# Between the first FFN and the mixer: norms on one engine, down products summed in PSUM, a new order of products

## The chip, the cores and the metric

The kernel runs on the 8 cores of one Trainium2 chip (two dies of four cores). Each core computes the decoder step for its own window of tokens, and no core waits for another. The metric is the device time of the slowest core in microseconds (us). Engines are named as in the profile: PE is TensorE (PEld its weight loads), DVE is VectorE, ACT is ScalarE, POOL is GpSimd, and SP issues the weight transfers.

## What is computed

The part of the reference that matters here is the first half-FFN and the input projection of the mixer behind it:

```python
def half_ffn(x, pre_g, post_g, w_gate, w_up, w_down):
    h = rmsnorm(x, pre_g)
    u = jax.nn.silu(h @ w_gate) * (h @ w_up)
    return x + 0.5 * rmsnorm(u @ w_down, post_g)

x = half_ffn(x, ...)                       # new x
h = rmsnorm(x, p['mix_pre_g'])             # the mixer's input norm
qa, ka, va, logf, qb, kb, vb, ga, gb = in_projection(h, p['w_in'], p['b_f'])
o_a = fox_prompt(qa, ka, va, logf)         # 8 heads, logits + c[t] - c[s], c = cumsum(logf)
```

Behind it come the dilated attention (12 heads in 3 groups), the gated merge and a second half-FFN over a core's own tokens. Everything is float32; each product is made of three matmuls on a high and a low part of both operands.

## The kernel before

**Data.** A core holds a window of 1024 tokens as columns (two halves of 512, four quarters of 256) and the model width of 1024 as 8 tiles of 128 rows. `acc` [128, 8, 1024] collects the down products and later holds the new x. `h` holds the normed input, high and low part. `xq[q]` is a quarter of x, 1024 KB.

**The order of work** is one list, `SCHEDULE`, written by hand in `schedule()` (L135 on). Each engine walks this list and issues what belongs to it for each step, so the order of two steps in the list is their order on every engine. A step `("ahead", s)` makes PE run product s at this place, while the other engines handle s where it stands itself. `plan()` gives each product a PSUM bank in turn (8 banks, later 2) and notes who last emptied the bank: PE waits for that in `pe_ready`.

**Weights** come in chunks of 128x1024 into a ring of three slots. ACT makes the high part (`act_split`, L618), DVE the low part (`dve_split`, L624). The split of chunk n is issued at the step behind the last product that uses chunk n-3 (`splits_at`); on ACT it also waits for that product. On both engines it stands in the queue, so what is in front of it delays it, and it delays what is behind it. Products of the second half load their chunk again ("again").

**The first FFN** makes for each tile f of the hidden width a gate product, `gate_scale` (DVE scales it, ACT applies silu), and an up product. At step `up1` POOL multiplies the silu output by the row of 1/rms (L1548), DVE makes u (L1907) from the product in PSUM, ACT its high part (L1667), DVE its low part (L1910). For the last two up products DVE makes that first multiplication itself (L1902). A pass of two f is followed by 8 down products for each half, which DVE adds to `acc` (L1919). The last pass is `LAST_DOWN` = 10, done one half after the other; its down products follow those of pass 9. At those of pass 10 ACT squares the finished tile of `acc` and scales it by the gain (L1676, L1677), and DVE adds up the squares in `sq_sum` (L1925).

**The norms.** `post_sum` q: PE sums squares over the 128 rows (L779), ACT takes the root (L787), DVE the reciprocal and two diagonal matrices (L806, L809). `post_row` q: PE turns these into a row over all partitions (L817), ACT copies it (L831), and `new_x` makes x for the quarter: DVE on tiles 0 to 4, POOL on tiles 5 to 7, each a multiplication (L845) and an addition (L849). `mix_high` q: ACT scales by the mixer's gain (L861) and makes the high part of h (L866), and `mix_low` makes the low part, again split between DVE and POOL (L871). `mix_square` q: ACT squares x (L877), POOL adds the 8 tiles to one (4, 2 and 1 tiles wide, L884 and L887). `mix_sum` and `mix_row` are as for the post norm. A product that reads a quarter of h waits in `wait_h` for both engines' low parts.

**The mixer's products** then run in this order on PE: key tile 0, value tile 0 (both for the first half), key 1, values 1 to 3, keys 2 and 3, the two forget products (L672 to L674, the second one "ahead" of its step), `mix_sum` 2 and 3, key 0's second half, query 0, values 4 to 7 (L2153 to L2155), and the scores of head 0 (L1053), which wait for the cumulated forget sums (`forget_sum` 0 to 3, a chain of ACT and DVE operations up to L1955) and for every bank to be empty. The 8 heads follow; the products left over fill the gaps between a head's parts (`fill`).

The x quarters 2 and 3 are loaded again by POOL (L1541) at the first down product of pass 10, second half.

Of the kernel before, what the change touches and what calls it, by code (L numbers as in the profile page):

```python
# [22 lines left out]
P = 128  # L23
D = 1024
KD = D // P
# [3 lines left out]
NT = 1024  # L29
# [105 lines left out]
def schedule():  # L135
# [13 lines left out]
    for i in range(last):  # L149
# [6 lines left out]
        if i:  # L156
# [3 lines left out]
    down = lambda i, half: [("down1", i, m, half) for m in range(KD)]  # L160
    wide = lambda half: [[(kind, f, half)] + ([("gate_scale", f, half)] if kind == "gate1" else [])
                         for f in (2 * last, 2 * last + 1) for kind in ("gate1", "up1")]
# [26 lines left out]
    s += [("scores", 0)] + ka(1)[1:] + [("recip", "a", 0), ("query", 1), ("query_split", 1)]  # L189
# [119 lines left out]
def plan():  # L309
# [3 lines left out]
    early = {}  # L313
    for step in SCHEDULE:
# [20 lines left out]
        bank = turn % (2 if narrow else 8)  # L335
        turn += 1
        if step not in early:
            emptied[who] += 1
        products[step] = Product(len(products), [chunk_no[n] for n in names], bank, who, emptied[who], user.get(bank))
# [72 lines left out]
def build(nc, A):  # L412
    ctx = ExitStack()
    with ctx:
# [40 lines left out]
        over_gate = Place(G0, G0 + 8 * HALF * 2)  # L455


        U1 = U0 + 16 * NT
        sq_sum, sq_tile = [None, None], [None, None]
        sq_sum[0] = Place(U1, U1 + 2 * NT)("sq_sum0", [P, HALF], F32)  # L460
        sq_tile[0] = [Place(U1 + at * NT, U1 + (at + 2) * NT)(f"sq_tile0{at}", [P, HALF], F32) for at in (4, 8)]
        sq_sum[1] = over_gate("sq_sum1", [P, HALF], F32)
        sq_tile[1] = [over_gate(f"sq_tile1{n}", [P, HALF], F32) for n in range(2)]
# [56 lines left out]
        def gate(n):  # L520
# [55 lines left out]
                     Place(QA0, pc.at)("prob_far1", [P, SPAN[2]], F32))  # L576
        ncum = pc("neg_cum", [P, NT], F32R)
# [87 lines left out]
        def pe_wide(pe, step, tiles, rhs, width, off=0):  # L665

            hi, lo = weights(step, width, off)
            out = None
            for n in range(tiles):
                r_hi, r_lo = rhs(n)  # L670
                out = bank_of(step, r_hi.shape[-1])
                pe.matmul(out, hi[:, n, :], r_hi, start=(n == 0), stop=False)  # L672
                pe.matmul(out, hi[:, n, :], r_lo, start=False, stop=False)  # L673
                last = pe.matmul(out, lo[:, n, :], r_hi, start=False, stop=(n == tiles - 1))  # L674
            last.then_inc(mm_done, 1)
# [24 lines left out]
        h_ready_pool, x_new_pool = S("h_ready_pool"), S("x_new_pool")  # L700
        DVE_TILES = 5
# [53 lines left out]
        def wait_h(eng, count, part=1):  # L755

            eng.wait_ge(h_ready, 2 * (count - 1) + part + 1 if count <= 4 else 4 + count)
            if count > 4:
                eng.wait_ge(h_ready_pool, count - 4)
# [4 lines left out]
        row_rinv, diag_done, post_normed_pool, mix_squares, mix_tree = (S(n) for n in (  # L764
            "row_rinv", "diagonals", "post_normed_pool", "mix_squares", "mix_tree"))
        x_kept = [S("x_kept0"), S("x_kept1")]

        def pe_row_sum(pe, step):
# [52 lines left out]
        def act_row(act, step):  # L821
            kind, q = step
            src = product(act, step, QUART)
            if kind == "post_row":
# [3 lines left out]
                if q >= 2:  # L828
                    act.wait_ge(x_new, q - 1)
                    act.wait_ge(x_new_pool, q - 1)  # L830
# [7 lines left out]
        def new_x(eng, step, tiles, normed_, done):  # L838

            q = step[1]  # L840
            n = tiles.stop - tiles.start
            eng.wait_ge(emptied["act"], PRODUCTS[step].empty)
            eng.wait_ge(post_scaled, KD * (q // 2 + 1))
            part = acc[:, tiles, quarter(q)]
            eng.tensor_tensor(part, part, rinv[:, q % 2:q % 2 + 1, :].broadcast_to([P, n, QUART]), ALU.mult  # L845
                              ).then_inc(normed_, 1)
            eng.wait_ge(normed_, q + 1)
            eng.wait_ge(xq_in[q], 16)
# [1477 lines left out]
```

## Time and profile before

| what | value |
|---|---|
| median of 3 runs | 1397.41 us (1397.21 to 1416.04) |
| the profiled execution's own time | 1401.97 us |
| span of its slowest core (core 2) | 1400.1 us |
| spans of the cores | 1377.9 to 1400.1 us |
| PE busy | 1298.6 us, 93% |
| DVE busy | 717.8 us, 51% |
| ACT busy | 481.0 us, 34% |
| POOL busy | 219.1 us, 16% |
| HBM traffic | 100 GB/s over the span |

The page gives busy time of each engine over the span; the trace behind it can be asked for a timeline of single instructions, for groups of equal instructions, and for stretches. A span is taken from the first to the last instruction of a core. The changed steps lie at about 690 to 960 us.

### The profile page before, as it was taken

To read this page: it belongs to the slowest core of one execution; us is meant where nothing else is said; L and a number is where in the kernel's file an instruction comes from. 1 tells how busy PE (TensorE), PEld (TensorE's weight loads), DVE (VectorE), ACT (ScalarE), POOL (GpSimd) and SP (SyncE) were. 2 spreads that over 40 slices of the span, in tenths; PEclk is the share of its full clock that TensorE was granted. 3 is DMA by queue.
4 is the path that set the end of the run, shared out by engine and by line. 5 is a ranking of instruction groups with operands and counts; after the bars stand their busy time and mean duration, and the time that the engine had idled before them with its cause. 6 is when DMAs were issued, how large, how long until landed. Compare 5 with 4: busy or idle time off the path is not lost. (4 is left out here: it accounts for less than half of the span.)

```text
span 1400.1 us, 17522 instructions; the slowest of 8 cores (1377.9 to 1400.1 us)
## 1 busy us (share of the span) xinstructions
PE 1298.6 (93%) x6886; PEld 1106.2 (79%) x6886; DVE 717.8 (51%) x1093; ACT 481.0 (34%) x847; POOL 219.1 (16%) x229
## 2 busy tenths in 40 slices
PE   5899999999999999999998678999997998978997
PEld 5688777777788888888886567688987786868997
DVE  6635252525243434434478755545343574567874
ACT  5321111111111121212255464433333353466773
POOL 0210100101101020100006551000003331210100
PEclk9999999999999999999999799899998785678999
DMA  7221233333212422101232332212035554455882
GB/s 211 51 60 46 52 71 64 78 57 68 64 61 55 111 68 83 61 31 60 75 91 61 121 67 79 83 48 69 22 109 173 171 153 165 136 165 190 280 270 75
DMA packets 45645, 138.42 MB, mean 99 GB/s; under 512 B 10219, under 2 KB 13965, under 8 KB 44595
## 3 DMA queue, kind: packets, MB, share of 16 engines
q1 hardware_dynamic: 31856, 113.27, 25.6%
q0 software_dynamic: 9152, 20.03, 7.2%
q10 hardware_dynamic: 4556, 3.99, 1.2%
q8 instruction: 56, 0.92, 0.3%
q14 instruction: 25, 0.20, 0.0%
HBM read 130.17 MB, written 9.75 MB: 100 GB/s over the span
## 5 line engine op out<-in xcount | busy, mean ns | idle before, releaser
L672 PE MATMUL ps<-h,w_hi 128*128 128x512 f32 (+2 forms) x832 | 328.6, 395 | 11.4 <-DVE w_lo L624 9.7
L624 DVE TENSOR_TENSOR w_lo<-w_raw,w_hi 128x1024 fp32r<-128x1024 f32 (+1 forms) x209 | 267.8, 1288 | 124.6 <-ACT w_hi L618 122.9
L673 PE MATMUL ps<-h,w_hi 128*128 128x512 f32 (+2 forms) x832 | 326.5, 392 | 0.0
L674 PE MATMUL ps<-h,w_lo 128*128 128x512 f32 (+2 forms) x832 | 324.5, 390 | 0.0
L618 ACT ACTIVATE w_hi<-w_raw 128x1024 fp32r<-128x1024 f32 (+1 forms) x209 | 215.6, 1041 | 195.5 <-PE ps L674 157.6
L672 PEld LDWEIGHTS ps<-h,w_hi 128*128 128x128 f32 x832 | 158.3, 190 | 49.8 <-DVE w_lo L624 10.6
L674 PEld LDWEIGHTS ps<-h,w_lo 128*128 128x128 f32 x832 | 158.2, 190 | 34.4
L673 PEld LDWEIGHTS ps<-h,w_hi 128*128 128x128 f32 x832 | 158.3, 190 | 33.4
L672 PE MATMUL ps<-u_hi,w_hi 128*128 128x512 f32 x352 | 138.3, 393 | 6.2 <-issue 3.3
L673 PE MATMUL ps<-u_lo,w_hi 128*128 128x512 f32 x352 | 137.5, 391 | 0.0
L674 PE MATMUL ps<-u_hi,w_lo 128*128 128x512 f32 x352 | 137.5, 391 | 0.0
L1919 DVE TENSOR_TENSOR acc<-acc,ps 128x512 f32<-128x512 f32 x160 | 105.6, 682 | 49.4 <-PE ps L674 48.6
L1548 POOL TENSOR_TENSOR gate_f<-gate_f,rinv_columns 128x512 f32<-128x512 f32 x42 | 54.4, 1296 | 487.1 <-ACT gate_f L1661 487.0
L1907 DVE TENSOR_TENSOR u_f<-ps,gate_f 128x512 f32<-128x512 f32 x44 | 30.4, 690 | 153.3 <-PE ps L674 95.8
L1667 ACT ACTIVATE u_hi<-u_f 128x512 fp32r<-128x512 f32 x44 | 27.8, 632 | 209.9 <-DVE u_f L1907 209.9
L1661 ACT ACTIVATE gate_f<-gate_f 128x512 f32<-128x512 f32 x44 | 27.8, 632 | 182.4 <-DVE gate_f L1888 182.4
L682 PE MATMUL ps<-h_own,w_hi 128*128 128x260 f32 x352 | 84.8, 343 | 4.3 <-DVE h_own L2061 4.3
L672 PEld LDWEIGHTS ps<-u_hi,w_hi 128*128 128x128 f32 x352 | 66.3, 188 | 23.7 <-issue 5.1
L2153 PE MATMUL ps<-w_hi,h 128*128 128x256 f32 (+1 forms) x264 | 78.4, 297 | 2.0 <-DVE w_lo L624 2.0
L684 PE MATMUL ps<-h_own,w_lo 128*128 128x130 f32 x352 | 79.8, 227 | 0.0
L1888 DVE TENSOR_TENSOR gate_f<-ps,rinv_columns 128x512 f32<-128x512 f32 x44 | 30.4, 690 | 94.0 <-PE ps L674 93.8
L674 PEld LDWEIGHTS ps<-u_hi,w_lo 128*128 128x128 f32 x352 | 66.4, 189 | 14.1
(332 smaller groups left out, 2095.8 us busy)
## 6 DMA issues: line engine op xcount, KB each, us to landing
w_raw<-w_chunks SPq DMA_DIRECT2D x201, 512.0 KB, 4.2
x_quarter<-x_t POOLq DMA_DIRECT2D x4, 1024.0 KB, 9.1
x_quarter<-x_t SPq DMA_DIRECT2D x3, 1024.0 KB, 16.4
bias_rows<-bias_row POOLq DMA_DIRECT2D x3, 1024.0 KB, 45.1
w_raw<-w_chunks SPq DMA_DIRECT2D x8, 384.0 KB, 4.6
bias<-bias_rows POOLq DMA_DIRECT2D x8, 256.0 KB
cache_rows<-cache_b ACTq DMA_DIRECT2D x4, 384.0 KB, 3.9
bias<-bias_rows POOLq DMA_DIRECT2D x8, 160.0 KB
```

Of the source, the lines that this page charges most:

```text
L618: act.activation(hi_of[at][:, 0:w], raw_of[raw][:, 0:w], ACT.Copy).then_inc(w_hi_done, 1)
L624: dve.tensor_tensor(lo_of[at][:, 0:w], raw_of[raw][:, 0:w], hi_of[at][:, 0:w].bitcast(F32), ALU.subtract).then_inc(w_lo_done, 1)
L672: pe.matmul(out, hi[:, n, :], r_hi, start=(n == 0), stop=False)
L673: pe.matmul(out, hi[:, n, :], r_lo, start=False, stop=False)
L674: last = pe.matmul(out, lo[:, n, :], r_hi, start=False, stop=(n == tiles - 1))
L682: pe.matmul(bank_of(step, 2 * NO).rearrange("p (a c) -> p a c", a=2), hi[:, n, :], both, start=(first and n == 0), stop=False)
L684: last = pe.matmul(bank_of(step, NO), lo[:, n, :], both[:, 0, :], start=False, stop=(end and n == tiles - 1))
L1548: pool.tensor_tensor(gate_f[:, n % 2, :], gate_f[:, n % 2, :], rinv_all[:, half * HALF:(half + 1) * HALF], ALU.mult).then_inc(gate_scaled, 1)
L1888: dve.tensor_tensor(gate_f[:, n % 2, :], src, rinv_all[:, half * HALF:(half + 1) * HALF], ALU.mult).then_inc(emptied["dve"], 1)
L1907: dve.tensor_tensor(u_f[:, n % 2, :], src, gate_f[:, n % 2, :], ALU.mult).then_inc(emptied["dve"], 1)
L1919: dve.tensor_tensor(acc[:, m, cs], acc[:, m, cs], src, ALU.add).then_inc(emptied["dve"], 1)
L2153: pe.matmul(out, h[:, k, 0, cs], hi_of[slot][:, at], start=(k == 0), stop=False)
```

## The change

1. `new_x`, `mix_low` and the adding of the squares (`mix_tree`) are steps of their own and run on DVE alone, over all 8 tiles; POOL has no part in them. POOL makes the multiplication at `up1` for all up products.
2. A down product of pass 9 and the one of pass 10 for the same tile and half are summed in the same PSUM bank. DVE adds the bank to `acc` once, at the product of pass 10. The two passes are interleaved in groups of four tiles.
3. `sq_sum` and three tiles of squares have one place for both halves; ACT waits for `post_sum` 1 before it uses them for the second half.
4. Order: `post_sum` 0 and 1 together before the first up product; key 0, then values 0 to 3, then keys 1, 2, 3; both forget products behind `mix_sum` 2 and 3, with `mix_row` 2 and 3 between them; key 1's second half and query 1 before the scores of head 0; key 2's second half and query 2 before head 0's parts. The fills of heads 0 to 3 hold correspondingly less.

```diff
-    s += sum(wide(0), []) + down(last - 1, 0) + down(last, 0)
-    g0, u0, g1, u1 = wide(1)
-    s += g0 + [("post_sum", 0)] + u0 + [("post_sum", 1), ("post_row", 0)] + g1 + [("post_row", 1), ("mix_high", 0)] + u1
-    first, second = down(last - 1, 1), down(last, 1)
+    down = lambda i, half, group: [("down1", i, m, half) for m in range(4 * group, 4 * group + 4)]
+    s += wide(0)
+    for group in range(2):
+        s += down(last - 1, 0, group) + down(last, 0, group)
+    g0, s0, u0, g1, s1, u1 = wide(1)
+    s += [g0, ("post_sum", 0), ("post_sum", 1), s0, u0, ("post_row", 0), ("new_x", 0), g1, s1]
+    s += [("post_row", 1), ("new_x", 1), ("mix_high", 0), u1] + down(last - 1, 1, 0) + [("mix_low", 0), ("mix_high", 1)]
+    first, second = down(last, 1, 0), down(last, 1, 1)
+    s += first[:2] + [("mix_low", 1), ("mix_square", 0)] + first[2:] + [("mix_square", 1), ("mix_tree", 0)]
+    s += down(last - 1, 1, 1) + [("mix_tree", 1)] + second
+    s += [("mix_sum", 0), ("mix_sum", 1)] + ahead(ka(0)[:1]) + [("post_sum", 2), ("post_sum", 3)]
+    s += [("mix_row", 0), ("mix_row", 1)] + ka(0)[:1] + va(0)[:1] + [("post_row", 2), ("new_x", 2)] + va(0)[1:2]
+    s += [("post_row", 3), ("mix_high", 2), ("new_x", 3)] + va(0)[2:4] + [("mix_high", 3), ("mix_low", 2)] + ka(1)[:1]
+    s += [("mix_low", 3), ("mix_square", 2)] + ka(2)[:1] + [("mix_square", 3), ("mix_tree", 2)] + ka(3)[:1]
+    s += [("mix_tree", 3), ("mix_sum", 2), ("mix_sum", 3), ("forget", 0), ("mix_row", 2), ("mix_row", 3), ("forget", 1)]
+    s += [("forget_sum", 0)] + ka(0)[1:] + [("query", 0), ("forget_sum", 1), ("query_split", 0)] + va(0)[4:5]
+    s += [("forget_sum", 2)] + va(0)[5:6] + [("forget_sum", 3)] + va(0)[6:] + ka(1)[1:] + [("query", 1)]
...
-    s += first[:4] + [("mix_high", 1), ("mix_square", 0)] + first[4:] + [("mix_square", 1)] + second
-    s += [("mix_sum", 0)] + ahead(ka(0)[:1]) + [("post_sum", 2), ("post_sum", 3), ("mix_sum", 1)] + ahead(va(0)[:1])
-    s += [("post_row", 2), ("mix_row", 0), ("mix_row", 1)] + ka(0)[:1] + va(0)[:1] + [("post_row", 3)] + ka(1)[:1]
-    s += [("mix_high", 2)] + va(0)[1:3] + [("mix_high", 3)] + va(0)[3:4] + [("mix_square", 2)] + ka(2)[:1]
-    s += [("mix_square", 3)] + ka(3)[:1] + [("forget", 0)] + ahead([("forget", 1)]) + [("mix_sum", 2), ("mix_sum", 3)]
-    s += ahead(ka(0)[1:]) + [("mix_row", 2), ("mix_row", 3), ("forget", 1), ("forget_sum", 0)] + ka(0)[1:]
-    s += [("query", 0), ("forget_sum", 1), ("query_split", 0)] + va(0)[4:5] + [("forget_sum", 2)] + va(0)[5:6]
-    s += [("forget_sum", 3)] + va(0)[6:]
...
-    fill[0], fill[1], fill[2] = ka(2)[1:] + qa(2), ka(3)[1:] + qa(3), va(1)[:4]
-    fill[3] = va(1)[4:]
+    fill[0], fill[1], fill[2], fill[3] = ka(3)[1:] + qa(3), va(1)[:3], va(1)[3:6], va(1)[6:]
...
-    s += [("scores", 0)] + ka(1)[1:] + [("recip", "a", 0), ("query", 1), ("query_split", 1)]
+    s += [("scores", 0), ("query_split", 1)] + ka(2)[1:] + [("recip", "a", 0), ("query", 2), ("query_split", 2)]
...
+        if step[:2] == ("down1", FFN_ITERS - 1):
+            bank, before = open_sum[step[2:]], None
+        else:
+            bank = turn % (2 if narrow else 8)
+            before = user.get(bank)
+            turn += 1
...
-                pe.matmul(out, hi[:, n, :], r_hi, start=(n == 0), stop=False)
+                pe.matmul(out, hi[:, n, :], r_hi, start=(first and n == 0), stop=False)
...
+        def dve_new_x(dve, q):
+            dve.wait_ge(emptied["act"], PRODUCTS["post_row", q].empty)
+            dve.wait_ge(post_scaled, KD * (q // 2 + 1))
+            part = acc[:, :, quarter(q)]
+            dve.tensor_tensor(part, part, rinv[:, q % 2:q % 2 + 1, :].broadcast_to([P, KD, QUART]), ALU.mult
+                              ).then_inc(post_normed, 1)
+            dve.wait_ge(post_normed, q + 1)
+            dve.wait_ge(xq_in[q], 16)
+            dve.tensor_tensor(part, part, xq[q][:, :, :], ALU.add).then_inc(x_new, 1)
...
-            pool.wait_ge(mix_squares, q + 1)
+            dve.wait_ge(mix_squares, q + 1)
...
-                elif kind == "up1" and NTH[step] < len(UPS) - 2:
+                elif kind == "up1":
...
-                    if m >= 3:
-                        act.wait_ge(post_sum, half * (KD - 1) + m - 2)
+                    if m >= 4:
+                        act.wait_ge(post_sum, half * (KD - 1) + m - 3)
+                    elif half:
+                        act.wait_ge(mm_done, PRODUCTS["post_sum", 1].n + 1)
...
-                    if n >= len(UPS) - 2:
-                        dve.wait_ge(gate_silu, n + 1)
-                        dve.tensor_tensor(gate_f[:, n % 2, :], gate_f[:, n % 2, :],
-                                          rinv_all[:, half * HALF:(half + 1) * HALF], ALU.mult).then_inc(gate_scaled, 1)
...
-                elif kind == "down1":
+                elif kind == "down1" and step[1] != LAST_DOWN - 1:
```

## Rows read from the trace of the kernel before

**Rows 1.** Busy time, granted clock and DMA of stretches, core 2 (start:end, length)

```profile
200.00:700.00 500.00, 499.33 (x2167) 404.26 (x2166) 200.92 (x262) 84.21 (x107) 50.80 (x43) 1.00 0.27 67
...
742.00:890.00 148.00, 114.86 (x560) 96.34 (x558) 92.65 (x107) 78.93 (x125) 61.63 (x35) 0.86 0.28 81
...
780.00:790.00 10.00, 5.59 (x26) 5.62 (x27) 8.33 (x19) 8.14 (x14) 0.00 (x0) 0.63 0.91 305
```

**Rows 2.** Timeline of PE, 742 to 891 us: start, us, then [idle before <-releaser]

```profile
742.74 0.39 PE L672 MATMUL ps<-u_hi,w_hi 128*128 128x512 f32 x1
...
755.22 0.77 PE L672 MATMUL ps<-u_hi,w_hi 128*128 128x512 f32 x1 [2.77 <-issue]
...
758.68 0.47 PE L672 MATMUL ps<-u_hi,w_hi 128*128 128x512 f32 x1 [0.57 <-issue]
...
766.87 0.47 PE L672 MATMUL ps<-u_hi,w_hi 128*128 128x512 f32 x1 [2.50 <-DVE w_lo L624]
...
784.41 1.84 PE L779 MATMUL ps<-ones,sq_sum 128*128 128x1 f32 x8 [5.83 <-DVE sq_sum L1925]
...
798.76 1.22 PE L817 MATMUL ps<-diagonals,ones 128*128 128x256 f32 x2 [4.81 <-DVE scaled_a L1969]
...
823.85 0.80 PE L672 MATMUL ps<-h,w_hi 128*128 128x512 f32 x1 [8.35 <-DVE w_lo L624]
...
876.59 0.76 PE L1053 MATMUL ps<-keys_a,q_a_hi 64*128 64x512 f32 x1 [8.31 <-DVE values_a L1994]
...
890.30 0.50 PE L1053 MATMUL ps<-keys_a,q_a_hi 64*128 64x512 f32 x1
```

**Rows 3.** Timeline of PE at full clock: 96 matmuls (four products) from first to last row

```profile
674.47 0.39 PE L672 MATMUL ps<-h,w_hi 128*128 128x512 f32 x1
...
696.69 0.40 PE L672 MATMUL ps<-u_hi,w_hi 128*128 128x512 f32 x1
```

**Rows 4.** Timeline of DVE: operations on two SBUF inputs, beside POOL and alone

```profile
736.45 3.11 DVE L845 TENSOR_TENSOR acc<-acc,rinv 128x1280 f32<-128x1280 f32 x1
...
752.10 2.29 DVE L1902 TENSOR_TENSOR gate_f<-gate_f,rinv_columns 128x512 f32<-128x512 f32 x1
...
793.54 1.49 DVE L845 TENSOR_TENSOR acc<-acc,rinv 128x1280 f32<-128x1280 f32 x1 [2.90 <-ACT rinv L831]
```

**Rows 5.** DVE groups by shape: count, busy us, mean ns

```profile
L738 DVE TENSOR_TENSOR acc<-acc 128x1024 f32<-128x1024 f32 x4 | 4.9, 1219 | 0.0
...
L871 DVE TENSOR_TENSOR h<-x_quarter,h 128x1280 fp32r<-128x1280 f32 x4 | 6.0, 1489 | 9.6 <-ACT h L866 9.6
```

**Rows 6.** Timeline of POOL: two larger of three adds of one quarter's squares

```profile
822.58 5.68 POOL L884 TENSOR_TENSOR acc<-acc 128x1024 f32<-128x1024 f32 x2
```

**Rows 7.** ACT: groups by shape, 690 to 900 us

```profile
L618 ACT ACTIVATE w_hi<-w_raw 128x1024 fp32r<-128x1024 f32 x27 | 28.0, 1047 | 16.7 <-PE ps L674 16.7
...
L877 ACT ACTIVATE acc<-acc 128x2048 f32<-128x2048 f32 x4 | 7.6, 1898 | 0.0
```

**Rows 8.** Timeline of ACT: mixer's gain and high part of one quarter

```profile
743.48 3.30 ACT L861 ACTIVATE x_quarter<-acc,gains_c 128x256 f32<-128x256 f32 x8
...
746.93 1.90 ACT L866 ACTIVATE h<-x_quarter 128x2048 fp32r<-128x2048 f32 x1
```

**Rows 9.** POOL's loads of x quarters 2 and 3 (L1541): us from issue to landing

```profile
DMA to landing us min/median/max: 6.7/8.6/10.6
```

**Rows 10.** Timeline of ACT behind the second forget product

```profile
857.26 0.72 ACT L1682 ACTIVATE lf_z<-lf_z,b_f_c 8x512 f32<-8x512 f32 x1 [1.40 <-DVE lf_z L1931]
...
862.07 0.31 ACT L1709 ACTIVATE k_out_f<-scaled_a 128x128 f32<-128x128 f32 x1
```

**Rows 11.** Timeline of DVE: second forget product emptied, and end of the forget sums

```profile
856.49 0.67 DVE L1931 TENSOR_TENSOR lf_z<-ps,rinv_columns 8x512 f32<-8x512 f32 x1
...
874.32 1.22 DVE L1955 TENSOR_TENSOR neg_cum<-lf_t,neg_cum 8x1024 fp32r<-8x1024 f32 x1 [0.73 <-ACT neg_cum L1699]
```

**Rows 12.** Timeline of PE in the heads: the wait in head 0

```profile
902.73 0.83 PE L1197 MATMUL ps<-prob_turned,values_a 128*128 128x256 f32 x4 [0.94 <-DVE prob_turned L1177]
```

More of the change, by code:

```diff
@@ L157, in schedule @@
             s += [("down1", i - 1, m, half) for m in range(KD) for half in range(2)]
[L160 to L166 removed]
+    wide = lambda half: sum(([("gate1", f, half), ("gate_scale", f, half), ("up1", f, half)]
+                             for f in (2 * last, 2 * last + 1)), [])
+    down = lambda i, half, group: [("down1", i, m, half) for m in range(4 * group, 4 * group + 4)]
     ahead = lambda steps: [("ahead", step) for step in steps]
@@ L334, in plan @@
             last_use[chunk_no[name]] = len(products)
-        bank = turn % (2 if narrow else 8)
-        turn += 1
-        if step not in early:
+        if step[:2] == ("down1", FFN_ITERS - 1):
[4 more added lines that the diff above has]
+            turn += 1
+        if step[:2] == ("down1", FFN_ITERS - 2):
+            open_sum[step[2:]] = bank
+        elif step not in early:
             emptied[who] += 1
-        products[step] = Product(len(products), [chunk_no[n] for n in names], bank, who, emptied[who], user.get(bank))
+        products[step] = Product(len(products), [chunk_no[n] for n in names], bank, who, emptied[who], before)
         user[bank] = products[step]
@@ L576, in build @@
                      Place(QA0, pc.at)("prob_far1", [P, SPAN[2]], F32))
+        sq = Place(pc.at, pc.at + 4 * NT)
+        sq_sum, sq_tile = sq("sq_sum", [P, HALF], F32), [sq("sq_tile0", [P, HALF], F32)]
+        over_qa = Place(QA0, QA0 + 4 * NT)
+        sq_tile += [over_qa(f"sq_tile{n}", [P, HALF], F32) for n in (1, 2)]
         ncum = pc("neg_cum", [P, NT], F32R)
@@ L663, in pe_first, with pe_wide @@
                 last.then_inc(mm_done, 1)
-        def pe_wide(pe, step, tiles, rhs, width, off=0):
+        def pe_wide(pe, step, tiles, rhs, width, off=0, first=True, end=True):
             hi, lo = weights(step, width, off)
@@ L671, in pe_wide @@
                 out = bank_of(step, r_hi.shape[-1])
-                pe.matmul(out, hi[:, n, :], r_hi, start=(n == 0), stop=False)
+                pe.matmul(out, hi[:, n, :], r_hi, start=(first and n == 0), stop=False)
                 pe.matmul(out, hi[:, n, :], r_lo, start=False, stop=False)
-                last = pe.matmul(out, lo[:, n, :], r_hi, start=False, stop=(n == tiles - 1))
+                last = pe.matmul(out, lo[:, n, :], r_hi, start=False, stop=(end and n == tiles - 1))
             last.then_inc(mm_done, 1)
@@ L836, in act_row @@
                 act.activation(rinv_all[:, quarter(q)], src, ACT.Copy).then_inc(emptied["act"], 1)
[L838 to L848, printed above, removed]
-            eng.tensor_tensor(part, part, xq[q][:, tiles, :], ALU.add).then_inc(done, 1)
+        def dve_new_x(dve, q):
[7 more added lines that the diff above has]
+            dve.tensor_tensor(part, part, xq[q][:, :, :], ALU.add).then_inc(x_new, 1)
         def act_mix_high(act, q):
             act.wait_ge(x_new, q + 1)
-            act.wait_ge(x_new_pool, q + 1)
             if q == 0:
@@ L1891, in _ @@
                     dve_row_sum(dve, step)
-                elif kind == "post_row":
-                    new_x(dve, step, slice(0, DVE_TILES), post_normed, x_new)
-                elif kind == "mix_high":
-                    mix_low(dve, step[1], slice(0, DVE_TILES), h_ready)
+                elif kind == "new_x":
+                    dve_new_x(dve, step[1])
+                elif kind == "mix_low":
+                    dve_mix_low(dve, step[1])
+                elif kind == "mix_tree":
+                    dve_mix_squares(dve, step[1])
                 elif kind == "up1":
@@ L1924, in _ @@
                                 dve.wait_ge(post_sum, half * (KD - 1) + one - 1)
[L1925 removed]
+                            dve.tensor_tensor(sq_sum[:, :], sq_sum[:, :], sq_tile[one % 3][:, :],
                                               ALU.add).then_inc(post_sum, 1)
```

47 lines of the change are left out of this document (14 added, 33 removed).

## The prediction

> **What bounds the kernel now.** I read the stretches first. From 200 to 700 us PE is busy without a gap at a granted clock of 1.00. From 742 to 890 us it is busy for 114.86 of 148 us and the clock is 0.86 [rows 1]. That is the stretch that the change rewrites; what comes before it cannot gain, since PE never waits there, and what comes after it is touched only in the fills of heads 0 to 3.
>
> Then the timeline of PE in this stretch. It shows seven waits: 2.77, 0.57, 2.50, 5.83, 4.81, 8.35 and 8.31 us, together 33.1 us [rows 2], exactly what the busy time leaves of 148. The reader should see that none is a transfer: each ends with DVE work (a bank emptied, a low part of weights, the sum of squares). From the first down product of pass 9 (742.74) to the scores of head 1 (890.30) are 147.6 us [rows 2]. Four products of 512 columns take 22.2 us at full clock [rows 3], so 5.56 us each, 1.39 for a down product, 2.8 for a value tile; a query is taken at 2.0 (a little over a third of a wide product's columns). The stretch holds 16 down products (22.2), six key and two forget products (44.5), 8 value tiles (22.4), two queries (4.0), the scores (2.3) and some 4 us of small norm products: 99.4 us. So 147.6 - 99.4 = 48 us are lost, 33 by waiting and 15 by the clock, which is granted at 0.63 right behind the 5.83 us wait [rows 1].
>
> Third, why DVE is late. Beside POOL its multiplication by the row takes 3.11 us and the 512-wide gate product 2.29; the same multiplication begun ahead of POOL's takes 1.49 [rows 4]. ACT is in all these chains: 3.30 + 1.90 us for gain and high part of a quarter [rows 8], 1.90 for its squares, 1.05 for a split [rows 7], nearly without a pause from one of these to the next.
>
> **What the change costs and saves, by engine.** DVE at 1.219 us for 1024 columns and 1.489 for 1280 [rows 5] gives 1.05 ns for a further column: 2.3 us for 2048, 0.68 for 512, 0.41 for 256.
> - Moved to DVE: multiplication, addition and low part grow from 1.49 to 2.3, 3 x 0.81 = 2.4 us a quarter; the tree of squares is 1.22 + 0.68 + 0.41 = 2.3 a quarter. Together 4 x 4.7 = 18.9 us more on DVE. POOL's tree needed 5.68 us for its two larger adds alone [rows 6], so the tree is over 3 us shorter as a step.
> - Down products: 8 additions to `acc` fewer in each half, 8 x 0.68 = 5.4 us. In the first half PE has no wait, so they are worth nothing; in the second they come off DVE. PE issues the same matmuls.
> - POOL's last partners on DVE go: 1.6 us in each of the two stretched operations of rows 4. If all multiplications, additions and splits beside POOL lose as much, some ten of them, that is 0 to 16 us; I take it as real, because a step alone is what I use below. The two gate products of 0.68 go back to POOL and lie under the up product (5.56 us).
> So DVE's total hardly changes (+18.9 - 5.4 - up to 16). The gain must come from when things are ready. I follow that on the before's clock.
>
> **The calendar.** Nothing moves up to 742.7, the end of the last up product; `post_sum` 0 and 1 together save a table switch on ACT that nobody waited for.
> 1. `new_x` 1 ends at about 747.2 (2 x 4.6 us on DVE from 734.2, with a split, a gate product and POOL's remaining multiplication between), u's low part at 749.3. The four products of pass 9 cover only until 748.1. Wait 1.2. Before, it took until 758.68 to begin pass 10, with 8 products issued; now 4 are out at 748.1.
> 2. ACT is then full: u's high part, split, quarter 1 (5.2), split, two tiles squared and scaled, squares of quarter 0 (1.9), two tiles, squares of quarter 1, split: until 766.8. DVE's split behind it ends at 768.0, `mix_tree` 1 at 770.3. PE ends pass 10 at 765.7 and its `mix_sum` 1 waits for that tree: wait 4.4. This is a new wait, and in PE's queue key 0 stands behind it.
> 3. DVE goes on to the last four tiles (8 operations of 0.6 to 0.7 and a split), `sq_sum` complete at 777.0 (784.26 before, the end of the 5.83 us wait). PE ends key 0 at about 776.3: wait 0.7.
> 4. Reciprocals need ACT's split, table load and roots: `mix_row` 1 at 780.8, wait 3.0. Then value 0, `post_row` 2, value 1, `post_row` 3, values 2 and 3 and key 1, without a wait to 798.7: at `post_row` 3 the bank of key 0 has been empty since 784, where before 4.81 us were lost [rows 2]. The load of x quarters 2 and 3 is issued at about 760, behind pass 9, and lands in 10.6 us [rows 9], long before `new_x` 2 at 785.9.
> 5. `new_x` 2 and 3 end at 790.5 and 795.5, ACT's two quarters at 795.7 and 801.5, then its two splits and DVE's: key 2 begins at 803.7, wait 5.0 (8.35 before).
> 6. Behind it DVE has key 1, low part of quarter 3, key 2, tree 2, a split, key 3 and tree 3 in one row: tree 3 ends at 820.7, PE has been done since 816.4: wait 4.4, again a new one.
> 7. Forget 0, rows, forget 1 to 833.7. ACT's forget sum (4.8 us, [rows 10]) stands ahead of the splits for values 4 to 7; these are complete at 845.2, while key 0's second half and query 0 end at 841.3: wait 3.9, new, the price of forget 1 no longer being ahead.
> 8. Forget 1 is emptied at 834.5. From there to the end of the forget sums it took 856.49 to 875.54, 19 us [rows 11]: now 853.5. PE has values, key 1's second half and query 1 until 864.0. The 8.31 us wait is gone; 0.9 remain for emptying query 1.
> Waits: 1.2 + 4.4 + 0.7 + 3.0 + 5.0 + 4.4 + 3.9 + 0.9 = 23.5 us for 33.1. For the clock I take 1 to 1.5 us behind each of the four longest of these, and 0.5 for the scores, 5.5 together for 15. Counted as a sum, the scores of head 0 end at 742.7 + 99.4 + 23.5 + 5.5 = 871.1; key 1's second half and query 1 are already done there, as at 890.30 before. Gain 19.2.
>
> **The heads.** Fills of heads 0 to 3 are 7.6, 8.4, 8.4, 5.6 us for 7.6, 7.6, 11.2, 11.2. With two pieces of fill a head shows a wait of 0.94 [rows 12]; heads 2 and 3, with four, had next to none. At most 0.9 in each of four heads, 3.6 for about 2: minus 1.6. A fill as short as in head 3 isn't in the trace; its bounds are 0 and the whole 5.6 us taken from it.
> Sum: 19.2 - 1.6 = 17.6 us. The profiled execution took 1401.97 us, of it 1400.1 span; it becomes 1384.4. It stands 4.6 above the median of 1397.4, which gives **1380 us** (-1.3%).
>
> **Bounds.** If the three new waits (4.4, 4.4, 3.9) don't arise because ACT's and DVE's queues run 4 us tighter than I laid them, and the clock loses 2: 17.6 + 12.7 + 3.5 = 34, which is 1364. If each of the eight waits is 1.5 us longer and the clock loses 8: 17.6 - 12 - 2.5 = 3, 1394.
>
> **Rivals.**
> - *The new waits are absorbed.* For it: ACT's chain in step 2 has two splits that could fall into pauses. Against: every one stands in the queue. Gain 25 to 34, middle 29: 1368.
> - *The order is given back.* Step 2 to 6 is a chain of ACT and DVE that PE only attends; each of three new waits doubles. For it: ACT is busy without a pause there. Gain 3 to 10: 1390.
> - *DVE becomes the bound, slower.* Place: the trees in steps 2 and 6. If DVE's long operations were not stretched by POOL, the 16 us stay and 18.9 - 5.4 = 13.5 us more lie on DVE; where DVE's queue is the last wait throughout, they go to PE: 33.1 + 13.5 us of waits, less the 8.31 that forget 1's place removes, and 1.6 in the heads: 1397.4 + 6.8 = 1404. It decides from where each of the twelve 2048-column steps takes 1.5 us more (17.6 / 12), 3.8 instead of 2.3. Against: 1.49 alone for 1280 [rows 4].
> - *A denser PE gets a lower clock.* If the granted clock fell as PE's waits go, the 99.4 us of work would lengthen: at the 0.86 of now [rows 1] by 16 us instead of my 5.5, gain 7, 1390. Against: all 8 cores work alike and the 500 us ahead were granted 1.00. The Trainium skill, "TensorE: Matmul & The Clock Gate", Part 1, says that a die whose cores run dense matmuls is limited to 13/16 of the clock. The rows from 200 to 700 us don't agree with it; by that rule the 99.4 us would take 23 us more, and the change would end near 1398 (an estimate from the page's figure).
> - *It doesn't do what it says.* PE's matmuls are equal in number; if the shared bank made pass 10 wait for a DVE that still drains pass 9, nothing would be saved. No step of DVE drains pass 9 now, so I give it nothing of its own.
>
> **Chances.** The forecast (gain 10 to 25) 0.58; absorbed 0.17, somewhat over half of it beyond 2% (1369.5), the least that a measurement of this kernel tells from no change; order given back 0.16; lower clock 0.05, a fifth of that down to the page's rule; DVE bound 0.04, a quarter of it beyond 2%. The range leaves out what is faster than 1366 and, above 1393, the last case and a part of the two before it. Faster 0.10, same 0.89, slower 0.01. Range 1366 to 1393.
>
> **What would show it.** Right: waits of `mix_sum` 1, key 2, `mix_sum` 2 and value 4 on PE of 3 to 5 us, no wait before the scores over 1.5, `mix_tree` at 2.3 us and no DVE operation on two SBUF inputs at twice its time; scores of head 0 near 869. Wrong: DVE additions over 2048 columns above 3 us, a wait over 2 us inside heads 1 to 3, a clock below 0.86 in the stretch, or the waits of step 2 and 6 absent.

## The result and the profile after

The changed kernel took 1383.8 us (median of 4 runs, 1380.8 to 1387.7), the kernel before 1397.3 us; the ratio is 0.988 with a 95% interval from 0.985 to 0.992. That is faster beyond the noise, by less than 2%. The forecast was 1380 us within 1366 to 1393. On a second chip the same kernel gave 0.991 (0.988 to 0.995) in 10 runs.

These lines of stretches, on the slowest core (core 6), answer to [rows 1]: columns are PE, PEld, DVE, ACT and POOL busy, then the granted clock. The same work (before: from the first down product of pass 9 to the start of head 1's scores; changed: to the end of head 0's scores, with key 1 and query 1 already done) took 147.6 us on core 2 and takes 132.6 on core 6. The mean over the eight cores is 147.0 before and 133.8 now; core 6 happens to have the least waits of the eight.

```profile
742.00:873.95 131.95, 111.91 (x556) 94.68 (x555) 89.03 (x112) 76.37 (x119) 7.39 (x12) 0.89 0.32 97
...
770.00:780.00 10.00, 9.83 (x37) 7.86 (x38) 8.62 (x18) 8.77 (x16) 0.00 (x0) 0.74 0.29 97
...
820.00:830.00 10.00, 9.77 (x33) 8.03 (x33) 4.16 (x9) 0.26 (x1) 2.00 (x3) 0.68 0.27 84
```

PE's waits in the timeline of the changed kernel, against [rows 2]:

```profile
748.43 0.52 PE L678 MATMUL ps<-u_hi,w_hi 128*128 128x512 f32 x1 [1.40 <-DVE u_lo L1901]
...
769.42 0.98 PE L780 MATMUL ps<-ones,acc 128*128 128x1 f32 x4 [2.99 <-DVE acc L884]
...
779.27 1.26 PE L818 MATMUL ps<-diagonals,ones 128*128 128x256 f32 x4 [0.17 <-DVE diagonals L810]
...
802.78 0.80 PE L678 MATMUL ps<-h,w_hi 128*128 128x512 f32 x1 [4.50 <-DVE w_lo L630]
...
820.23 0.98 PE L780 MATMUL ps<-ones,acc 128*128 128x1 f32 x4 [4.31 <-DVE acc L884]
...
847.47 0.58 PE L2145 MATMUL ps<-w_hi,h 128*128 128x256 f32 x1 [4.35 <-DVE w_lo L630]
...
870.09 0.46 PE L1050 MATMUL ps<-keys_a,q_a_hi 64*128 64x512 f32 x1 [2.33 <-DVE q_f L1468]
```

They sum to 20.05 us, for 33.1; the mean over the eight cores is 21.6, for 32.5. The reader should see that the old waits were not simply removed. The one at key 2 has its old releaser, a split, and is 4.50 us for 8.35. The others stand at new places with new releasers (the tree of squares, L884, twice; a split, L630, at values 4 to 7).

DVE's timeline shows new x of quarter 1 and the tree of quarter 0, alone on DVE: 2.28 and 2.29 us for eight tiles, where [rows 4] have 3.11 for five beside POOL, and 1.95 + 0.43 us for the tree, where POOL took over 7 (5.68 in [rows 6] and 1.60 for its third addition).

```profile
741.69 2.28 DVE L843 TENSOR_TENSOR acc<-acc,rinv 128x2048 f32<-128x2048 f32 x1
744.00 2.29 DVE L847 TENSOR_TENSOR acc<-acc,x_quarter 128x2048 f32<-128x2048 f32 x1
...
761.84 1.95 DVE L881 TENSOR_TENSOR acc<-acc 128x1024 f32<-128x1024 f32 x2
763.82 0.43 DVE L884 TENSOR_TENSOR acc<-acc 128x256 f32<-128x256 f32 x1
```

**A measure for the experiments.** Times of a whole run spread, because the part behind the first dilated scores (L1050, in the changed kernel at 1069.47 on core 6) takes 296 to 311 us on the different cores of one execution before, and 299 to 315 in the changed kernel. So I compare the *stretch*: from the first down product of pass 9, second half, to the first matmul of the dilated scores, mean over the cores. It contains the change and all the work whose order it moves. Each value comes from one profiled execution, two for the changed kernel. Before: 343.4 us (338 to 348). Changed: 330.4 (328 to 333) in its first profile, 330.2 in that of the second chip.

| kernel | stretch, us | ratio to before (95%) |
|---|---|---|
| before | 343.4 | 1 |
| changed | 330.4, 330.2 | 0.988 (0.985 to 0.992), 0.991 (0.988 to 0.995) |
| changed, POOL shares all again | 343.9 | 0.999 (0.997 to 1.000) |
| changed, POOL shares new x and low part | 337.5 (cores 0 to 3) | no interval |
| changed, POOL makes the tree | 331.4 | no interval |
| changed, no sum in the bank | 332.9 | 0.991 (0.988 to 0.995) |
| changed, old order behind pass 10 | 335.7 | no interval |
| before, DVE alone | 343.2 | 0.998 (0.997 to 1.000) |
| changed, key 0 first | 333.1 | no interval |
| changed, forgets ahead | 322.1 (cores 0 to 5) | no interval |
| changed, forget sum later | 329.5 (cores 0 to 5) | no interval |
| changed, both of these | 322.4 | 0.986 (0.979 to 0.994) |
| both, and key 0 first | 324.4 | 0.986 (0.982 to 0.989) |

In three of the profiles two or four cores ran at a lower clock than the rest, and the mean is over the others, as noted; the changed kernel's own means over cores 0 to 3 and over cores 0 to 5 are 330.5 to 330.9.

### The profile page after: what moved, and what is told of

Read it like the earlier page. It is cut to its first block and busy times, and to the rows that moved or that the text cites. A ratio compares the mean times of both kernels' runs of the same rounds, so it can differ in the third digit from the quotient of the medians.

```text
span 1384.0 us, 17430 instructions; the slowest of 8 cores (1372.5 to 1384.0 us)
## 1 busy us (share of the span) xinstructions
PE 1299.2 (94%) x6886; PEld 1106.9 (80%) x6886; DVE 706.6 (51%) x1087; ACT 481.6 (35%) x847; POOL 162.5 (12%) x206
## 5 line engine op out<-in xcount | busy, mean ns | idle before, releaser
L630 DVE TENSOR_TENSOR w_lo<-w_raw,w_hi 128x1024 fp32r<-128x1024 f32 (+1 forms) x209 | 262.2, 1261 | 122.3 <-ACT w_hi L624 120.6
L1910 DVE TENSOR_TENSOR acc<-acc,ps 128x512 f32<-128x512 f32 x144 | 95.6, 682 | 49.3 <-PE ps L680 48.7
```

Of the source, the lines that this page charges most:

```text
L630: dve.tensor_tensor(lo_of[at][:, 0:w], raw_of[raw][:, 0:w], hi_of[at][:, 0:w].bitcast(F32), ALU.subtract).then_inc(w_lo_done, 1)
L1910: dve.tensor_tensor(acc[:, m, cs], acc[:, m, cs], src, ALU.add).then_inc(emptied["dve"], 1)
```

## Experiments

### Does the new order carry the gain, or DVE alone, or only both?

**POOL shares again**, in the changed kernel:

```diff
+                elif kind == "new_x":                       # in POOL's queue, tiles 5 to 7
+                    new_x(pool, step[1], slice(DVE_TILES, KD), post_normed_pool, x_new_pool)
+                elif kind == "mix_low":
+                    mix_low(pool, step[1], slice(DVE_TILES, KD), h_ready_pool)
+                elif kind == "mix_tree":
+                    dve_mix_squares(pool, step[1])
...
-                    dve_new_x(dve, step[1])                 # in DVE's queue
+                    new_x(dve, step[1], slice(0, DVE_TILES), post_normed, x_new)
...
-                    dve_mix_low(dve, step[1])
-                elif kind == "mix_tree":
-                    dve_mix_squares(dve, step[1])
+                    mix_low(dve, step[1], slice(0, DVE_TILES), h_ready)
```

> The changed kernel with one part undone: POOL again makes tiles 5 to 7 of new x and of the low part of h, and adds the squares; order, bank sums and gate products as changed. Theory A (the stretch is a chain of ACT and DVE steps, and each step that DVE makes alone is shorter than the shared one): a quarter of new x takes some 6 us instead of 4.6, the tree of squares some 7 instead of 2.4, so the waits at mix_sum 1, key 2 and mix_sum 2 (3.0, 4.5, 4.3 us in the changed kernel) grow by 3 to 5 us each; 1393 to 1398 us, nearly all of the gain lost. Theory B (the new order alone carries the gain): the waits grow by under 1 us each, 1384 to 1387.

All of the gain is gone. PE's timeline on core 3 shows where (pass 9 begins at 740.95 there, at 741.39 on core 6 of the changed kernel):

```profile
752.51 0.77 PE L678 MATMUL ps<-u_hi,w_hi 128*128 128x512 f32 x1 [5.92 <-DVE u_lo L1912]
...
775.28 0.98 PE L784 MATMUL ps<-ones,acc 128*128 128x1 f32 x4 [4.31 <-DVE acc L1921]
780.92 0.98 PE L784 MATMUL ps<-ones,acc 128*128 128x1 f32 x4 [4.66 <-DVE acc L1921]
...
817.50 0.79 PE L678 MATMUL ps<-h,w_hi 128*128 128x512 f32 x1 [7.93 <-DVE w_lo L630]
```

The wait ahead of pass 10 is 5.92 us for 1.40 and the one at key 2 is 7.93 for 4.50. Key 2 begins 76.2 us behind pass 9 in the mean over the cores, for 62.4 in the changed kernel, so the whole loss arises ahead of it. With only four down products as cover, the new order needs the shorter steps. Theory B is out.

**The order undone**, with DVE alone and the bank sum kept (the list of before from `mix_sum` 0 on, and its fills):

```diff
+    s += [("mix_sum", 0)] + ahead(ka(0)[:1]) + [("post_sum", 2), ("post_sum", 3), ("mix_sum", 1)] + ahead(va(0)[:1])
...
+    s += [("forget", 0)] + ahead([("forget", 1)]) + [("mix_sum", 2), ("mix_sum", 3)]
```

> The changed kernel up to the last down product, then the order of before (key 0, value 0, key 1, values 1 to 3, forget 1 ahead, key 1's second half and query 1 behind the scores of head 0, old fills), with DVE alone for new x, low part and squares. Theory A: the wait before the scores (8.3 us before) returns to 6 to 8 us, the wait of value 4 (4.4) goes, key 2's stays near 5; 1387 to 1391 us, about a third to a half of the gain lost. Theory B: all of it lost, 1395 to 1397. Theory D (POOL off the path carries it alone): nothing lost, 1382 to 1385.

Its four runs give no interval (1389.9 and 1392.8 are the two lowest); the stretch says it: 335.7 us, 5.3 of the 13 us lost, as theory A said. The waits of the old list are back (core 2), the last one to the hundredth of [rows 2]:

```profile
815.58 0.79 PE L681 MATMUL ps<-h,w_hi 128*128 128x512 f32 x1 [10.16 <-DVE w_lo L633]
868.79 0.76 PE L1053 MATMUL ps<-keys_a,q_a_hi 64*128 64x512 f32 x1 [8.31 <-DVE values_a L1988]
```

**DVE alone in the kernel before:**

```diff
-        DVE_TILES = 5
+        DVE_TILES = KD
-                    pool_mix_squares(pool, step[1])
+                    pool_mix_squares(dve, step[1])       # at the same step, on DVE
```

> The kernel before with one part of the change alone: DVE makes all 8 tiles of new x, low part and tree of squares; order, down products and gate products as before. Theory A: the stretched DVE operations go (POOL adds nothing beside them), the waits of 2.5, 5.8 and 8.35 us shrink by 1 to 3 us each, the 8.3 us before the scores stays; 1388 to 1393 us. Theory B: 1396 to 1398. Theory D: 1382 to 1386. DVE as the bound (the 18.9 us it takes over come through): over 1399.

Its median gain is 0.2%, with 0.3% as the bound, and not the 4 to 9 us of theory A: 343.2 us for the stretch. The waits only changed places (core 2); the one that was 8.35 grew to 10.16.

```profile
766.57 0.77 PE L672 MATMUL ps<-u_hi,w_hi 128*128 128x512 f32 x1 [3.95 <-DVE w_lo L624]
784.94 1.52 PE L777 MATMUL ps<-ones,sq_sum 128*128 128x1 f32 x8 [4.27 <-DVE sq_sum L1917]
...
825.23 0.79 PE L672 MATMUL ps<-h,w_hi 128*128 128x512 f32 x1 [10.16 <-DVE w_lo L624]
878.59 0.76 PE L1049 MATMUL ps<-keys_a,q_a_hi 64*128 64x512 f32 x1 [8.31 <-DVE values_a L1986]
```

So the parts don't add: DVE alone 0, the rest without it 0, both together 13 us. The kernel with the old order behind pass 10 stands between: it has DVE alone, the new order up to the last down product and the sum in the bank, and keeps 7.7 of the 13 us. How much of the 7.7 is the order and how much the bank, no run separates; in the full change the bank is worth 2.6 (below).

### Which of POOL's shares costs it?

The tree alone on POOL, in the changed kernel:

```diff
+                elif kind == "mix_tree":
+                    dve_mix_squares(pool, step[1])      # in POOL's queue
...
-                elif kind == "mix_tree":
-                    dve_mix_squares(dve, step[1])       # in DVE's
```

> The changed kernel with only the tree of squares back on POOL (new x and low part stay on DVE). The kernel with all of it back on POOL needed 343.9 us from pass 9 to the dilated scores, the changed one 330.3. Theory A: a tree takes 6 to 8 us on POOL for 2.4, but beside DVE, so mix_sum 1 waits some 3 to 5 us longer and mix_sum 2 some 2 to 4 us longer, and DVE's operations beside it are stretched: 334 to 338 us. Rival (the tree alone is the whole loss): 342 to 345. Rival (the tree doesn't matter): 329 to 332.

331.4 us: the rival was right, by itself the tree hardly matters. PE waits longer at `mix_sum` 1 (6.04 us on core 1, until POOL's tree of quarter 1 ends), yet key 2 waits 4.68 for 4.50 and begins 64.2 us behind pass 9 in the mean, for 62.4.

And the other two alone: new x and low part shared as in the first experiment, the tree left on DVE.

```diff
+                elif kind == "new_x":                       # in POOL's queue, tiles 5 to 7
+                    new_x(pool, step[1], slice(DVE_TILES, KD), post_normed_pool, x_new_pool)
+                elif kind == "mix_low":
+                    mix_low(pool, step[1], slice(DVE_TILES, KD), h_ready_pool)
...
+                    pool.wait_ge(h_ready_pool, 4)           # ahead of a later load, which the tree ordered before
...
-                    dve_new_x(dve, step[1])                 # in DVE's queue
+                    new_x(dve, step[1], slice(0, DVE_TILES), post_normed, x_new)
...
-                    dve_mix_low(dve, step[1])
+                    mix_low(dve, step[1], slice(0, DVE_TILES), h_ready)
```

> The changed kernel with new x and the low part of h shared with POOL again (tiles 5 to 7), but the tree of squares on DVE; POOL also waits for its last low part before it loads the masks. Theory A: new x takes 6 us a quarter for 4.6, two quarters in a row, ahead of the low part of u: the wait at the first product of pass 10 is 5 to 6 us for 1.4, the one at key 2 is 7 to 8 for 4.5; 337 to 341 us from pass 9 to the dilated scores. Rival (only the tree matters): 329 to 332.

337.5 us on cores 0 to 3, as theory A said, with the same waits ahead of pass 10 and key 2 as with everything shared (core 1, where pass 9 begins at 742.71):

```profile
754.25 0.77 PE L678 MATMUL ps<-u_hi,w_hi 128*128 128x512 f32 x1 [5.90 <-DVE u_lo L1913]
...
812.14 0.80 PE L678 MATMUL ps<-h,w_hi 128*128 128x512 f32 x1 [7.93 <-DVE w_lo L630]
```

New x and low part cost 7.1 us, the tree 1.0, both together 13.5. No run takes the remaining 5 apart, but the traces show where they arise. With everything shared (core 3), the timelines of POOL, PE and DVE have the end of the tree of quarter 1, `post_sum` 2 and new x of quarter 2:

```profile
779.72 1.06 POOL L891 TENSOR_TENSOR acc<-acc 128x256 f32<-128x256 f32 x1
...
789.88 0.95 PE L784 MATMUL ps<-ones,sq_sum 128*128 128x1 f32 x8
...
796.22 1.48 DVE L849 TENSOR_TENSOR acc<-acc,rinv 128x1280 f32<-128x1280 f32 x1
```

With new x and low part alone shared (core 1), PE and DVE:

```profile
784.52 0.95 PE L784 MATMUL ps<-ones,sq_sum 128*128 128x1 f32 x8
...
790.86 1.48 DVE L849 TENSOR_TENSOR acc<-acc,rinv 128x1280 f32<-128x1280 f32 x1
```

In the first, the sum of squares is complete at 782.19 (DVE's last addition, L1927), but PE comes to `post_sum` 2 without a wait only at 789.88. In its queue stand `mix_sum` 1, which waited for POOL's late tree until 780.92, and then the whole of key 0. Counted from pass 9, `post_sum` 2 is at 48.9 us for 41.8 in the second, and new x of quarter 2 at 55.3 for 48.1. The two shares meet in PE's queue: the late new x moves the trees on POOL back, and the late tree holds key 0 and all that stands behind it.

### The sum in the bank

```diff
-        if step[:2] == ("down1", FFN_ITERS - 1):
-            bank, before = open_sum[step[2:]], None
+        bank = turn % (2 if narrow else 8)
-                elif kind == "down1" and step[1] != LAST_DOWN - 1:
+                elif kind == "down1":
```

> The changed kernel, but DVE adds pass 9 and pass 10 to acc each by itself (8 more additions of 0.6 us in each half). Theory A: in the second half four of them lie in DVE's pause before the mixer's low part, four stand ahead of mix_tree 1 where DVE pauses 1.5 us; the wait at mix_sum 1 grows by 1 us, sq_sum is complete 1 us later; 1384 to 1387 us. Theory C (the bank sum carries the gain, since DVE is the bound): all 4.8 us return on the path, 1388 to 1391.

332.9 us, 2.6 more than the changed kernel, where theory A allowed up to 3 and theory C asked for all of 4.8. The 8 additions of 0.6 us in the second half were worth about half their time.

### PE's waits or the chain behind them?

```diff
-    s += [("mix_sum", 0), ("mix_sum", 1)] + ahead(ka(0)[:1]) + [("post_sum", 2), ("post_sum", 3)]
+    s += ahead(ka(0)[:1]) + [("mix_sum", 0), ("mix_sum", 1), ("post_sum", 2), ("post_sum", 3)]
```

> The changed kernel, but PE makes key 0 ahead of mix_sum 0 and 1, so that the wait of 3.0 us for mix_tree 1 has work in its place. Theory A (the chain of ACT and DVE through the squares, the roots and new x sets when key 2 can begin; PE only attends it): the 3.0 us turn up again in front of post_sum 2 or mix_row 0, key 2 begins within 1 us of 802.8, and the stretch from pass 9 to the dilated scores stays at 329 to 331 us. Theory E (PE's waits are what is lost, each by itself): the stretch falls by 2.5 to 4 us, to 326 to 328.

The 3.0 us at `mix_sum` 1 did go, and came back behind key 0:

```profile
765.78 0.50 PE L678 MATMUL ps<-h,w_hi 128*128 128x512 f32 x1 [2.02 <-DVE w_lo L630]
...
774.92 1.02 PE L780 MATMUL ps<-ones,sq_sum 128*128 128x1 f32 x8 [2.54 <-DVE sq_sum L1916]
...
778.98 2.04 PE L818 MATMUL ps<-diagonals,ones 128*128 128x256 f32 x4 [3.04 <-DVE diagonals L810]
...
784.50 0.59 PE L818 MATMUL ps<-diagonals,ones 128*128 128x256 f32 x2
```

The stretch is 2.7 us longer. Theory A's main point holds, that PE's wait isn't what is lost here, but it missed that the stretch gets longer: key 2 begins 64.2 us behind pass 9 in the mean over the cores, for 62.4. Behind the two waits the four row products took 2.04 us, for 1.26 on core 6 of the changed kernel, and value 0 began slowly as well (its first matmuls 0.78 and 0.41 us for the 0.28 of the last ones). `post_row` 2 came 44.7 us behind pass 9 in the mean, for 42.8. On this row the next new x hangs, and through it key 2.

The changed kernel shows the same on its own cores. The first row product begins 37.9 us behind pass 9 on all 16 cores of its two profiles, whatever PE waits ahead of it. Where that wait is 1.25 to 1.28 us (11 cores), `post_row` 2 follows at 43.3 to 43.4 us; where it is 0.73 or less (5 cores), at 41.8. Core 0 of the first profile is one of the 11:

```profile
777.74 1.77 PE L818 MATMUL ps<-diagonals,ones 128*128 128x256 f32 x4 [1.25 <-DVE diagonals L810]
778.95 0.78 PE L2145 MATMUL ps<-w_hi,h 128*128 128x256 f32 x1
```

So a wait just ahead of a small product on the chain is a costly place in this kernel: the slow matmuls behind it delay the chain and not only PE.

**The two waits at the end.** The forgets ahead, and the forget sum later:

```diff
-    s += [("mix_tree", 3), ("mix_sum", 2), ("mix_sum", 3), ("forget", 0), ("mix_row", 2), ("mix_row", 3), ("forget", 1)]
-    s += [("forget_sum", 0)] + ka(0)[1:] + [("query", 0), ("forget_sum", 1), ("query_split", 0)] + va(0)[4:5]
+    s += [("mix_tree", 3)] + ahead([("forget", 0)]) + [("mix_sum", 2), ("mix_sum", 3)] + ahead([("forget", 1)])
+    s += [("mix_row", 2), ("mix_row", 3), ("forget", 0), ("forget", 1)]
+    s += ka(0)[1:] + [("query", 0), ("forget_sum", 0), ("query_split", 0), ("forget_sum", 1)] + va(0)[4:5]
```

> The changed kernel with forget 0 ahead of mix_sum 2, forget 1 behind it (both emptied behind mix_row 3), and forget_sum 0 moved behind query 0, so that ACT's split for values 4 to 7 doesn't stand behind its exponentials. Theory A: nothing but PE's own order makes these two waits (4.3 us at mix_sum 2, 4.4 at value 4), because ACT and DVE have pauses there; both fall below 1 us, the scores of head 0 come 6 to 9 us sooner, unless the forget sums (19 us behind the second forget product) become what they wait for, which would take back 1 to 4 us: stretch 322 to 327 us, time 4 to 8 us under the changed kernel. Theory F (the chain of the forget sums sets the scores): no gain, 329 to 331.

322.4 us, 8 less than the changed kernel. The wait at `mix_sum` 2 is gone and the one at value 4 halved; 3.0 us remain before the scores (core 3; other cores also wait 1.3 us in front of query 1):

```profile
803.32 0.79 PE L679 MATMUL ps<-h,w_hi 128*128 128x512 f32 x1 [4.50 <-DVE w_lo L631]
839.79 0.39 PE L2146 MATMUL ps<-w_hi,h 128*128 128x256 f32 x1 [2.04 <-DVE w_lo L631]
863.44 0.47 PE L1051 MATMUL ps<-keys_a,q_a_hi 64*128 64x512 f32 x1 [3.01 <-DVE q_f L1469]
```

Each move alone; first the forgets ahead:

```diff
-    s += [("mix_tree", 3), ("mix_sum", 2), ("mix_sum", 3), ("forget", 0), ("mix_row", 2), ("mix_row", 3), ("forget", 1)]
+    s += [("mix_tree", 3)] + ahead([("forget", 0)]) + [("mix_sum", 2), ("mix_sum", 3)] + ahead([("forget", 1)])
+    s += [("mix_row", 2), ("mix_row", 3), ("forget", 0), ("forget", 1)]
```

> The changed kernel with forget 0 ahead of mix_sum 2 and forget 1 behind it, forget_sum 0 where it was. Both moves together gave 322.4 us. Theory A: the wait at mix_sum 2 (4.3) goes, the one at value 4 (4.4) stays: 325 to 327 us. Rival (the moves work only together): 329 to 331.

Then the forget sum later:

```diff
-    s += [("forget_sum", 0)] + ka(0)[1:] + [("query", 0), ("forget_sum", 1), ("query_split", 0)] + va(0)[4:5]
+    s += ka(0)[1:] + [("query", 0), ("forget_sum", 0), ("query_split", 0), ("forget_sum", 1)] + va(0)[4:5]
```

> The changed kernel with forget_sum 0 behind query 0 and nothing else. Theory A: the wait at value 4 falls from 4.4 to about 1 us; the forget sums end some 6 us later, at the time when the scores of head 0 are due, so that 1 to 3 us come back there: 327 to 330 us. Rival: 331 or more, the whole of it comes back before the scores.

The forgets ahead gave 322.1 us by themselves, more than expected: the wait at value 4 didn't stay at 4.4 but fell to 3.35, and from 742 to 890 us the granted clock is 0.92 to 0.94, for 0.89 to 0.91 on the cores of the changed kernel. With the forget sum later it is 329.5 us, for 330.7 to 330.9 of the changed kernel on the same six cores. That is some 1.3 us, while the changed kernel's cores differ by 5 among themselves, so it is barely shown. Its wait at value 4 fell to 2.0, and 1.3 in front of query 1 and 0.7 before the scores came back. The first move is the one to make.

**Both moves and key 0 first** (the edits of the two experiments with these names, in one kernel):

```diff
+    s += ahead(ka(0)[:1]) + [("mix_sum", 0), ("mix_sum", 1), ("post_sum", 2), ("post_sum", 3)]
...
+    s += [("mix_tree", 3)] + ahead([("forget", 0)]) + [("mix_sum", 2), ("mix_sum", 3)] + ahead([("forget", 1)])
```

> Both changes of order together (key 0 ahead of mix_sum 0, and the forgets as in the kernel beside it). Theory A: as the forgets alone, within 1 us. Theory E: a further 2.5 to 4 us less than the forgets alone.

324.4 us: with key 0 first the forgets lose 2 us again, as key 0 first did alone. In time, these two kernels stand at 0.986 to before, the changed one beside them on the same chip at 0.991. The intervals overlap; that the better order beats the changed kernel is shown by the stretch (8 us in the mean), not by the runs' times.

**The changed kernel once more**, without an edit, on the second chip:

> The changed kernel itself, on the same chip as the three beside it, as their measure. All theories: 1380 to 1390 us; from the first down product of pass 9 to the first dilated scores 328 to 333 us on each core, as in its first profile (343 for the kernel before).

It repeated: 330.2 us in the mean, 1387.0 us in time, 1402.5 for the kernel before there.

## Why the prediction was right, and where its sizes were off

- **Size and sign** were right: a gain of 17.6 us was forecast, 13.5 by the medians, some 16 by the ratio, 13.0 by the stretch. The parts of the sum fit less well than the total.
- **The reading of before.** The prediction says that each of the seven waits ends with DVE work. Its rows name "issue" for two of them (2.77 and 0.57 us) and not DVE. Nothing in the sum hangs on it.
- **Step 1** held to 0.2 us: the wait ahead of pass 10 is 1.40 (1.2 forecast), and the experiment with POOL shows what it hangs on.
- **Steps 2 to 4**: the new wait at `mix_sum` 1 is there: 2.99 us on core 6 and 3.00 on core 7 of the first profile, 3.9 to 4.1 on the other 14 cores of the two, for 4.4. The 0.7 behind key 0 is absent everywhere, and the 3.0 at `mix_row` 1 is at most 1.28 (0.17 on core 6). The matmuls of key 0 in PE's timeline show part of why. On core 6 the first 12 start 0.43 us apart, the other 12 at 0.23:

```profile
770.83 0.63 PE L679 MATMUL ps<-h,w_hi 128*128 128x512 f32 x1
771.26 0.63 PE L680 MATMUL ps<-h,w_lo 128*128 128x512 f32 x1
...
775.61 0.39 PE L679 MATMUL ps<-h,w_hi 128*128 128x512 f32 x1
775.84 0.39 PE L680 MATMUL ps<-h,w_lo 128*128 128x512 f32 x1
...
778.15 0.95 PE L780 MATMUL ps<-ones,sq_sum 128*128 128x1 f32 x8
```

  From 770.26 to 778.15 are 7.9 us for the 5.56 of [rows 3]. The time is spent, but as clock. On core 0, behind a wait of 4.08 us, it is 7.0 us.
- **Steps 5 to 7**: 4.50, 4.31 and 4.35 us for 5.0, 4.4 and 3.9, with the releasers that were named. That what stands in front of a split delays it on two engines, the argument behind steps 5 and 7, fits the first and the last of them.
- **Step 8**: 2.33 us for 0.9, over the 1.5 that the prediction set as a sign. Query 1 is emptied behind a split on DVE, which the calendar had left out:

```profile
868.51 1.22 DVE L630 TENSOR_TENSOR w_lo<-w_raw,w_hi 128x1024 fp32r<-128x1024 f32 x1 [0.26 <-ACT w_hi L624]
869.65 0.28 DVE L1468 TENSOR_TENSOR q_f<-ps,q_f 128x130 f32<-128x130 f32 x1
```

- **The clock term was the mis-sized one.** 5.5 us were forecast for 15 before. From 741.39 (pass 9 on core 6) to 873.95 are 132.6 us; less the 99.4 of work and 20.05 of waits, 13.1 remain, and 12.8 in the mean over the cores. In the mean the same work went from 147.0 to 133.8 us: the waits gave 10.8 us (9.6 forecast), the rest, which the prediction calls clock, 2.4 and not 9.5. On core 6 the granted clock is 0.74 and 0.68 in the two stretches shown above, behind waits of 2.99 and 4.31 us.
- **The heads** were to cost 1.6 us. From the end of the work above to the key product in head 4 (960.88 before on core 2, 942.92 now on core 6), with the same products in it, it takes 68.9 us in the mean before and 69.1 now. The short fill shows no wait inside head 3. Before, the cores differ by more than the forecast cost (66.0 to 70.6), and in the two kernels with the old order and DVE alone the mean is 66.6. So the new fills may cost some 2 us; no run tests them alone.
- **What DVE's gift is worth.** The prediction took it that DVE's total hardly changes and that the gain must come from when things are ready. The kernel before with DVE alone bears this out: DVE is busy for 717.5 us, for 717.8 before, and the stretch gains 0.2. In the changed kernel DVE is busy for 706.6.
- **The rivals.** The lower clock for a denser PE didn't come: 0.89 for 0.86 in the stretch, and 0.92 to 0.94 with the forgets ahead, where PE waits still less. The Trainium skill's limit of 13/16 ("TensorE: Matmul & The Clock Gate", Part 1) was the page's case of this rival: by it the end was to be near 1398. The traces of the kernel before and the changed one don't agree with it: all eight cores have 1.00 from 200 to 700 us. A level of 0.81 does occur in this case. In the profile with new x and low part shared, cores 4 and 5 were granted 0.81 from 200 to 350 us with PE busy throughout, and the other six 1.00. DVE didn't become the bound (a 2048-column step is 2.3 us). "Order given back" would have been 1390; of its three new waits none doubled.

## To carry to other kernels

Lay the queues of all engines out as a calendar before changing an order. What a wait costs is decided by which engine's queue holds the next link, and moves that are worth nothing alone (shorter steps, less cover) were worth 4% of the stretch together here. A small product that waits for late data also holds the large product behind it in the queue, and with it a step whose data were ready long before. Count a removed wait only if the next link of the chain comes sooner; otherwise it returns behind the next product, or as a slow clock. Where full executions scatter by more than the effect, compare a stretch that ends at a mark in the same work on every core, and compare means over the cores: one core against another can differ by 5 us.

## What the runs showed of the hardware

DVE and POOL slow each other in both directions. Where both run on two inputs in SBUF, POOL's 512-wide product took 2.51 us for the 1.30 it takes elsewhere, while DVE's addition took 3.01 for 1.49 (the changed kernel with POOL's share, core 3). DVE's timeline:

```profile
745.76 3.01 DVE L853 TENSOR_TENSOR acc<-acc,x_quarter 128x1280 f32<-128x1280 f32 x1
```

and POOL's timeline there:

```profile
744.45 2.97 POOL L853 TENSOR_TENSOR acc<-acc,x_quarter 128x768 f32<-128x768 f32 x1
747.38 2.51 POOL L1552 TENSOR_TENSOR gate_f<-gate_f,rinv_columns 128x512 f32<-128x512 f32 x1
```

POOL's addition of 2.97 us had begun at 744.45 and ended at 747.42; from there to DVE's end at 748.77 are 1.35 us, near DVE's 1.49 alone. From that end to POOL's own at 749.89 are 1.12, near its 1.30. So here the later one waits for the earlier. The Trainium skill ("SBUF — State Buffer", "Who interferes with whom") says: "Issue order, not op shape, decides who blocks." These rows agree.

The second finding is the exchange of waits for clock. On core 6 of the changed kernel a product of 5.56 us took 7.9 behind a wait of 3 us, and the forecast wait behind it did not appear. On the 11 cores where a wait of 1.25 us or more stood ahead of the rows, the next row came 1.5 us later than on the other five.
